# Moving four S5 output tables from the modulation loop to behind the key tiles, and changing what the third-group squares wait for

## The diff under test

`CL_BEHIND` keeps tables 0 to 7 in the modulation loop. Tables 8 to 11 go behind the key tiles of head 0, and 12 to 15, which stood there, behind those of head 1. A third tile for squares, `sq1_2`, is placed at the start of the region `T` (over `bbre`); from group 2 on the squares alternate between `sq1_0` and `sq1_2`. The first square of group 2 no longer waits for all table writes to have landed, but for all 16 tables computed (`clw`) and GpSimd's 16 B tables computed (`xc`); the wait for the landed writes (`written`) moves to the diagonal of group 2 (`dg1` lies over `clo1` and `clo2`) and to the first shift of group 2.

```diff
--- before.py
+++ after.py
@@ -380,6 +380,7 @@
     t.ptab = m("ptab_sb", [128, 2, 8, 128])
     t.cosp, t.sinp = t.ptab[:, 0], t.ptab[:, 1]
     t.acc1 = m("acc1", [128, 512]); t.sq1 = [m(f"sq1_{i}", [128, 512]) for i in range(2)]; t.dg1 = m("dg1", [128, 4, 128])
+    t.sq1.append(nc.alloc_sbuf_tensor_at("sq1_2", [128, 512], F32, offset=T))
     m = Map(nc, SG + 8192, MT)
     t.sa, t.sb = m("sa", [128, 576]), m("sb", [128, 576])
     t.clo = [m(f"clo{i}", [128, 576], BF16) for i in range(3)]
@@ -561,6 +562,11 @@
 def ring_sem(s, block):
     n = RING_SLOT[block]
     return s.mod_in if n == EX else s.ring[n]
+
+
+def sq1_of(g, i):
+
+    return i % 2 if g < 2 else 2 * (i % 2)
 
 
 def written(e, s):
@@ -1130,12 +1136,13 @@
             if g:
                 full_wait(e, t, s, ("tot1", g - 1))
             if g == 2:
-                written(e, s)
+                e.wait_ge(s.clw, 16)
+                e.wait_ge(s.xc, 16)
             e.activation(t.acc1[:], x_of(g)[:, k, :], AF.Square).then_inc(s.sq1, 1)
             return
         if i >= 2:
             e.wait_ge(s.acc1, i - 1)
-        e.activation(t.sq1[i % 2][:], x_of(g)[:, k, :], AF.Square).then_inc(s.sq1, 1)
+        e.activation(t.sq1[sq1_of(g, i)][:], x_of(g)[:, k, :], AF.Square).then_inc(s.sq1, 1)
 
     def root(g):
         freed_wait(e, s, ("tot1", g))
@@ -1144,6 +1151,7 @@
     def shift(g, k):
         i = 16 * (g - 2) + k
         if i == 0:
+            written(e, s)
             for j in range(4):
                 e.wait_ge(s.xw[j], 64)
         if k < 15:
@@ -1212,6 +1220,8 @@
 
     for q in range(4):
         v_prefix(0, q)
+        cl_out(8 + q)
+    for q in range(4):
         cl_out(12 + q)
     squares(2, 0, 16); state(0)
     v_prefix(1, 0); v_prefix(1, 1); v_prefix(1, 2); v_prefix(1, 3); root(2); state(1)
@@ -1436,7 +1446,7 @@
     root(4)
 
 
-CL_BEHIND = [(k,) for k in range(12)] + [(), (), (), ()]
+CL_BEHIND = [(k,) for k in range(8)] + [()] * 8
 PREP_EA, PREP_F, PREP_END = 5, 8, 31
 MODS = (1, 0, 2, 4, 3, 5)
 
@@ -1454,7 +1464,7 @@
         e.wait_ge(s.sq1, 16 * g + k + 1)
         if i:
             e.wait_ge(s.acc1, i)
-        e.tensor_tensor(t.acc1[:], t.acc1[:], t.sq1[i % 2][:], op=ALU.add).then_inc(s.acc1, 1)
+        e.tensor_tensor(t.acc1[:], t.acc1[:], t.sq1[sq1_of(g, i)][:], op=ALU.add).then_inc(s.acc1, 1)
 
     def mean1(g):
         p = full_wait(e, t, s, ("tot1", g))
@@ -1466,6 +1476,8 @@
         e.wait_ge(s.inv1, g + 1)
         if g:
             full_wait(e, t, s, ("bc1", g - 1))
+        if g == 2:
+            written(e, s)
         e.tensor_tensor(t.dg1[:], t.identf.unsqueeze(1).to_broadcast([128, 4, 128]), t.rs[:, 0:4].unsqueeze(2).to_broadcast([128, 4, 128]), op=ALU.mult).then_inc(s.diag1, 1)
 
     def modulation(n, src):
@@ -1561,8 +1573,11 @@
 
     for q in range(4):
         k_prefix(0, q)
+        clx(8 + q)
+    for q in range(4):
+        k_prefix(1, q)
         clx(12 + q)
-    k_prefix(1, 0); k_prefix(1, 1); k_prefix(1, 2); k_prefix(1, 3); adds1(2, 0, 16); mean1(2); diag1(2)
+    adds1(2, 0, 16); mean1(2); diag1(2)
     scaled1(2, 0, 8); k_prefix(2, 0); scaled1(2, 8, 16); k_prefix(2, 1); adds1(3, 0, 8); k_prefix(2, 2); adds1(3, 8, 16); k_prefix(2, 3); k_prefix(3, 0); k_prefix(3, 1); mean1(3); diag1(3)
     k_prefix(3, 2); k_prefix(3, 3); scaled1(3, 0, 16)
 
```

## The computation

```python
mod = (silu(c) @ w_ada + b_ada)[:, None, :]
sh1, sc1, g1, sh2, sc2, g2 = jnp.split(mod, 6, axis=-1)
h = rms_norm(x, norm1_w) * (1.0 + sc1) + sh1
q, k, v, g, u = jnp.split(h @ w_in, ..., axis=-1)
q, k = rotary(q, pos), rotary(k, pos)
ret = head_group_norm(retention(q, k, v), ret_norm_w)     # 4 heads, chunked
ret_out = silu(g) * ret
# S5: 64 groups of 16 channels, each with 64 complex states
lam_bar = jnp.exp(lam * dt)
b_bar = ((lam_bar - 1.0) / lam)[..., None] * b_mat
_, states = lax.associative_scan(_ssm_combine, (a, bu), axis=1)
y = jnp.einsum('gpn,blgn->blgp', c_mat, states).real + d_skip * u   # C times powers of lam_bar
ssm_out = gelu(y) * sigmoid(gelu(y) @ w_glu + b_glu)
x = x + g1 * (concat([ret_out, ssm_out]) @ w_out)
h = rms_norm(x, norm2_w) * (1.0 + sc2) + sh2
gate, up = jnp.split(h @ w_gate_up, 2, axis=-1)
x = x + g2 * ((silu(gate) * up) @ w_down)
return rms_norm(x, final_norm_w)
```

## The kernel as it stood

| | |
|---|---|
| median of 3 timed runs | 1828.55 us (1827.93 to 2019.24) |
| profiled execution, its own time | 1823.3 us |
| its span, slowest core (of 1812.9 to 1822.3) | 1822.3 us |
| PE busy | 1673.6 us, 92% |
| DVE busy | 693.0 us, 38% |
| ACT busy | 468.2 us, 26% |
| POOL busy | 326.2 us, 18% |
| PE busy in 50 to 100, 100 to 150, 150 to 200, 200 to 250 us | 7.68, 32.32, 38.13, 47.14 us |
| DVE busy in the same stretches | 43.50, 48.80, 28.70, 32.84 us |
| DMA share in the same stretches | 1.02, 1.02, 1.01, 0.67 |
| chain that ended last | PE 80%, DVE 11%, DMA 4% |

### Profiler output for the unedited kernel

One profiled execution on the slowest core, in us unless ns is written; L12 is line 12 of the kernel. 1 busy time (PEld: TensorE's weight loads), 2 busy tenths in 40 slices (PEclk: granted clock), 3 DMA queues, 4 the chain that ended last, 5 costly groups with the idle time before them and its releaser, 6 DMA issues.

```text
span 1822.3 us, 27653 instructions; the slowest of 8 cores (1812.9 to 1822.3 us)
## 1 busy us (share of the span) xinstructions
PE 1673.6 (92%) x10472; PEld 927.6 (51%) x10472; DVE 693.0 (38%) x1149; ACT 468.2 (26%) x784; POOL 326.2 (18%) x400
## 2 busy tenths in 40 slices
PE   0157899999899999999999999999999999999996
PEld 0136776555577677544444444444444444444476
DVE  5897475998832422434610111011111101011255
ACT  3312357677322122412600000000000000002232
POOL 2672230443522312200000000000000000001010
PEclk9988999999999999999999999999999999999998
DMA  9999855666597785898457665434453344327522
GB/s 240 204 174 229 146 133 102 120 121 153 110 167 144 147 142 105 191 215 155 90 93 132 122 115 94 84 67 78 77 109 73 70 82 80 70 48 117 90 93 93
DMA packets 54144, 222.18 MB, mean 122 GB/s; under 512 B 6912, under 2 KB 23296, under 8 KB 34688
## 3 DMA queue, kind: packets, MB, share of 16 engines
q0 software_dynamic: 25056, 165.69, 52.9%
q1 hardware_dynamic: 26080, 50.28, 8.6%
q10 hardware_dynamic: 2880, 4.46, 0.8%
HBM read 369.03 MB, written 12.85 MB: 210 GB/s over the span
## 4 chain that ended last, share of the span: by engine, by line
PE 80%; DVE 11%; DMA 4%; issue 3%; ACT 1%; DVEq 0%; POOL 0%; SPq 0%; ACTq 0%; POOLq 0%
PE psum L1089 33%; PE psum L1099 17%; PE psum L1080 6%; PE psum L984 5%; PE psum L975 5%; PE psum L918 4%; DVE acc L1457 3%; PE psum L900 2%; PE psum L1062 2%; DVE sb L1524 1%; DVE w L1620 1%; DMA xb<-xT 1%; DMA ring<-w_in 1%; DMA extra<-w_mod 1%; DVE w L1634 1%
## 5 line engine op out<-in xcount | busy, mean ns | idle before, releaser
L1089 PE MATMUL psum<-h,ring 128*128 128x512 bf16 x2816 | 609.1, 379 | 0.0
L1089 PEld LDWEIGHTS psum<-h,ring 128*128 128x128 bf16 x2816 | 275.2, 98 | 333.1 <-issue 2.3
L1857 DVE TENSOR_TENSOR act<-psum,sgb 128x512 bf16<-128x512 f32 x88 | 60.9, 692 | 528.8 <-PE psum L1089 528.2
L1400 ACT ACTIVATE sgb<-psum 128x512 bf16<-128x512 f32 x88 | 52.4, 597 | 692.3 <-PE psum L1089 692.3
L1099 PE MATMUL psum<-act,ring 128*128 128x512 bf16 x836 | 180.8, 379 | 2.1 <-DVE act L1857 2.1
L1787 DVE SCALAR_TENSOR_TENSOR x<-psum,g,x 128x512 f32<-128x512 f32 (+1 forms) x109 | 74.8, 686 | 281.5 <-PE psum L1099 219.9
L1099 PEld LDWEIGHTS psum<-act,ring 128*128 128x128 bf16 x836 | 81.6, 98 | 101.2 <-issue 3.0
L1099 PE MATMUL psum<-act,kept 128*128 128x256 bf16 (+1 forms) x858 | 125.0, 308 | 0.0
L984 PE MATMUL psum<-ring,h 128*128 128x256 bf16 x1024 | 113.3, 273 | 1.4 <-DMA ring<-w_in 1.4
L918 PE MATMUL psum<-h,ring 128*128 128x512 bf16 x512 | 113.0, 379 | 0.0
L975 PE MATMUL psum<-h,ring 128*128 128x512 bf16 x512 | 111.7, 379 | 0.0
(11 more groups left out here) (236 smaller groups left out, 1717.0 us busy)
## 6 DMA issues: line engine op xcount, KB each, us to landing
ring<-w_gu POOLq DMA_DIRECT2D x44, 1024.0 KB, 7.8
ring<-w_ada POOLq DMA_DIRECT2D x32, 1024.0 KB, 14.7
ring<-w_in POOLq DMA_DIRECT2D x24, 1024.0 KB, 16.2
xb<-xT SPq DMA_DIRECT2D x16, 1024.0 KB, 22.0
ring<-w_out POOLq DMA_DIRECT2D x14, 1024.0 KB, 13.8
ring<-w_dn POOLq DMA_DIRECT2D x19, 704.0 KB, 6.1
ring<-w_mod POOLq DMA_DIRECT2D x12, 1024.0 KB, 20.8
kept<-w_dn POOLq DMA_DIRECT2D x13, 704.0 KB, 25.2
```

The lines of the kernel that those rows point to most:

```text
L1089: ins = e.matmul(p, w[:, int(kind == "up"), kc, :], t.h2[:, kc, tok(g)], start=(kc == 0), stop=(kc == 15))
L1400: e.activation(t.sgb[k % 2][:], p, AF.Silu).then_inc(free_of(s, gates[k]), 1)
L1857: e.tensor_tensor(t.act[:, f % 22, tok(g)], p, t.sgb[k % 2][:], op=ALU.mult).then_inc(free_of(s, ("up", f, g)), 1)
```

## Forecast, written ahead of the run

TensorE's wait for the third-group total was taken as the bound; key tiles 3.3 us earlier and squares 1 to 4 us earlier bring the total about 3 us forward, giving 1825.5 us, range 1819 to 1830 us.

## Measured

Run time stayed within half a per cent, up by 0.5%.

The changed kernel takes 1839.37 us (median of 5 runs, 1836.74 to 1843.52) against 1828.85 us for the kernel before, a ratio of 1.005 with a 95% interval of 1.003 to 1.007. A second timing beside the kernel before gave 1837.67 against 1830.05 us, ratio 1.0029 (1.0003 to 1.0056). It is slower by 7.6 to 10.5 us, where 3 us less was forecast. Where a range of times is given, runs in which the cores of one die showed a lower granted clock than the others are left out of it; medians of single experiments hold all their runs.

The account below looks back on a forecast made before the run.

Parts of the forecast that it names:

- What bounds the stretch: TensorE, done at about 210.3 us, idles 2.86 us until the third-group total at 213.17 us; only an earlier total helps.
- 3.3 us from the shorter loop: Modulation loop: of tables 8 to 11 only table 8 precedes the last block's buffer release; key tiles start 3.3 us earlier.
- The second term: Third-group squares: begin at table 15 computed, not at the last write's landing (about 199.5 us); 1 to 4 us earlier.
- the hope of 3.6 us: Head 1's key tiles: one with a table takes about 3.6 us, not 4.33; four steps end at 199 to 202 us.
- The danger that was named: Writes of tables 12 to 15, issued up to 14 us later, delay diagonal and shifts some 3 us: 1831 us.

## Afterwards

### Why the prediction was wrong

**Main cause.** The change took four tables out of the modulation loop (some 10 us of VectorE: 3.27 us for table 8 and about 2.2 us for each of the other three, as from 139.89 to 142.10 us in the trace before), whose end is set by the landing of the last `w_mod` block and not by VectorE; there they cost nothing. It put four more tables, with the key tiles of head 1, in front of the third group's squares, into the serial stretch on VectorE behind the last block, 4.33 us the pair of key tile and table. With the squares freed of table writes but all tables in their old places, the stretch from the last `w_mod` block to the third group's h took 116.6 us; with the change it took 127.0 and 127.4 us in two traces; before it was 119.7 and 121.1 us. The kernel went from 1828.85 to 1839.37 us, and in a second timing from 1830.05 to 1837.67 us.

**What bounds the stretch: right.** It was said that TensorE waits 2.86 us for the third group's total and that only a total that comes earlier helps. The total is indeed the gate: with the change TensorE stood idle for 3.7 to 8.8 us ahead of it, and with the squares freed alone, where it came in time, the kernel took 1825.5 to 1827.1 us in six of ten runs, against 1827.3 to 1831.3 us before.

**The step that failed first: 3.3 us from the shorter loop.** It was forecast that table 8, 134.97 to 138.24 us, stands ahead of the release of the last block's buffer, so that its removal brings the last block and everything behind it 3.3 us forward. The release did come earlier, the block did not. On one chip the kernel before and the change without tables 12 to 15 issued the last load at 145.3 and 142.4 us and used its block at 161.6 and 162.1 us (medians of 8 cores); VectorE's waits in 130 to 175 us on core 1 rose from 7.5 to 16.8 us, so the time taken out turned into waiting. The DMA share between 140 and 170 us was 0.99 to 1.02 on core 1 of both traces, and in the changed kernel TensorE waited for each of the last three blocks, 2.12, 7.04 and 6.96 us. The 17.38 us of the last load was treated as a fixed latency, but it grew with the earlier issue: on core 1 of the same two traces it was 17.41 and 19.67 us, and on the slowest core of the changed kernel 25.68 us. The third group's x loads share the DMA engines with it. In one call, with the long loop, the last block was used at 168.1 us with the x loads free and at 163.2 us with them held back; with them held back the short loop reached 162.8 us, so the loop's length gives nothing there either. The Trainium skill, "DMA: Bandwidth & Descriptors", section "Queues, rings and completion order", says that each DMA engine takes turns between the queues that have work for it; the 5 us that the weight block, on GpSimd's queue, lost to the x loads on SyncE's agree.

**The second term was mis-sized: the first square.** It was forecast that the eight key tiles and tables end between half a microsecond earlier and 2.5 us later than the landing of the last write did, counted from the same start. The first square came 35.4 us after the first key tile instead of 32.5 us, 2.9 us later. Each pair took 4.33 us, as the pairs before did; the hope of 3.6 us, taken from steps of the loop, was not fulfilled once in eight pairs. Behind a key tile the last two steps of a table took 1.28 and 1.09 us, in the late steps of the loop 0.75 and 0.76 us; no run tested why.

**The danger that was named happened as well.** The forecast had named late writes that hold back the diagonal and the shifts as the way to a slower kernel, at 1831 us; its size was about right, but it was left out of the sum. On the slowest core the last write took 21.43 us to land and the diagonal waited 5.05 us for it. With a diagonal tile of its own the changed kernel took 1835.9 instead of 1837.67 us, so this wait is worth about 2 us, not the main part.

**What was not seen: the clock after a longer wait.** The total came 53.5 us after the last block's use, while TensorE, with its waits for weights, was ready for it after some 47 us (median with the squares freed alone). TensorE idled 3.7 to 8.8 us ahead of it, and in the windows read behind that wait the granted clock was 0.5 to 0.6. The key tile behind the total took a median of 5.9 and 5.6 us in the two traces after. Before it took 3.65 and 4.5 us: there too some cores, one of them the slowest of the first trace, needed 5.32 us behind an idle stretch of 2.86 us. From total to spread 4.4 to 5.2 us became 8.4 to 8.6 us, of which a diagonal tile of its own gave back only 1.3 us.

**The sum.** Forecast: 3.3 us from the loop and about 0 from the squares, so 3 us less and 1825.5 us. Measured within the stretch: 0 from the loop, 2.9 us to the first square, 3 to 4 us from total to spread, which makes 6 to 7 us more; the times differ by 7.6 and 10.5 us. Between those 6 to 7 us and the 10.5 us of the first timing some 3 us stay unassigned; its interval reaches down to 5.5 us (0.003 of 1828.85). Some 2 us of them may lie behind the stretch, where the traces before took 1534.6 us to the end of the core (median) and those after 1537.0 and 1536.2 us; what makes them is not known.

What the freed squares are worth by themselves is known only roughly: the traces show 3 to 4 us in the stretch and the ranges of the times some 3 us, but the ratio over eight of its runs, 1.0008 (0.9978 to 1.0038), holds two at 1842 us and does not resolve it.

### What to carry to other kernels

Before work is moved out of a loop, look whether the loop's last steps wait for that engine or for data: here, with the DMA engines full, the freed time became waiting, and the moved work was paid in full at its new place. A time to landing read while the DMA engines are full is no fixed latency to add behind an earlier issue: here a load issued 3 us earlier was used 0.5 us later. And when a wait is replaced by an earlier event, count what is put in front of that event at the same time; here 14.8 us of landing were traded for 17.3 us of key tiles and tables (4 times 4.33).

### What the runs showed of the hardware

- Two kernels with the same code up to the last `w_mod` block (the squares freed alone; tables 12 to 15 behind head 1's key tiles) used that block at 166.6 to 169.7 us on one chip and at 161.2 to 162.6 us on another. The kernel before took 1820.8 to 1824.6 us in the one call, and medians of 1829.5 and 1830.05 us in two others. So two traces can differ by 6 us that no line of code explains. Counted from the use of the last block, the repeated traces of each kernel agreed within 1.4 us (119.7 and 121.1 us; 127.0 and 127.4 us).
- A table write of 144 KB took 14.79 us to land in the trace before, 21.43 us after, and 24.52 us where the x loads had been held back.
- TensorE's granted clock stood at 0.50 behind an idle stretch of 6.07 us, and a tile of 3.65 us took 5.86 us.
